# Projection matmuls regrouped around the delta rule's waits in a hybrid decoder layer

### What does this kernel compute?

```
proj = rms_norm(x) @ w_in                       # 1024 -> 4104 columns
r = retention(rq, rk, rv)                       # 4 heads of 64
d = gated_delta_rule(dq, dk, dv, decay, beta)   # 4 heads of 128:
    # A = I + strict(beta * (k k^T) * gamma);  solve A [u w] = rhs;  state scan
c = hgrn2(hq, 1 - f, hi, log f)                 # 4 heads of 64
h = x + concat(r, d, c) @ w_out
out = rms_norm(h + moe(rms_norm(h)))            # 32 experts, 2 for each token
```

### What does the change do?

Group 4's last two contraction steps, which stood behind the diagonal transposes, now run before the products `qk` and `kS`, in front of the wait for `A`. Two steps of group 5 stay behind the transposes. In level 4, one step of group 5 (k = 6) now runs in front of the wait for the HGRN pair, and one (k = 7) rather than two ends the level. No operation is added or removed. In the last tile there is no next tile, and these groups are empty.

```diff
                 each_head(4, khT, khT, "kk")
-                group(4, 4, 6)
+                group(4, 4, 8)
                 E.wait("gam", i)
                 each_head(0, khT, cy, "qk")
                 E.wait("gc", i)
                 each_head(5, khT, S, "kS")
                 E.wait("A", i)
                 diagonal_transposes()
-                group(4, 6, 8)
                 group(5, 0, 2)
 
                 for l in range(1, LEVELS):
...
                     if l <= 4:
+                        if l == 4:
+                            group(5, 6, 7)
 
                         E.wait("hKQ", i, l)
                         if l > 1:
                             E.wait("hatt", i, l - 1)
...
                     from_pairs((0,) if final else (0, 1))
                     if l <= 4:
-                        group(5, (2, 4, 5, 6)[l - 1], (4, 5, 6, 8)[l - 1])
+                        group(5, (2, 4, 5, 7)[l - 1], (4, 5, 6, 8)[l - 1])
```

### Where does the old version spend its time?

How to read it: one execution, slowest core, us unless ns; L and a number is a source line. 1 busy time by engine, 2 the same in 40 slices (tenths; PEclk the granted TensorE clock), 3 DMA queues, 4 the chain that set the end, 5 groups by cost and what they waited for, 6 DMA issues and landing times.

```text
span 1574.3 us, 37571 instructions
## 1 busy us (share of the span) xinstructions
PE 1458.9 (93%) x15114; PEld 912.2 (58%) x15114; DVE 692.5 (44%) x1951; ACT 464.2 (29%) x1315; POOL 246.9 (16%) x319
## 2 busy tenths in 40 slices
PE   7989999999999999999987489999999999999994
PEld 4555665656656656566555256666666666666651
DVE  1664773846737648477386731111111111111116
ACT  2831924527428245173271000001000000000002
POOL 0000001001000010010000032333333333333320
PEclk9999999999999999999986689999999999999997
DMA  9945655556456465574540549999999999999857
GB/s 374 393 149 178 232 167 202 168 180 223 165 187 210 155 211 166 173 254 140 194 175 1 200 167 391 368 360 353 357 357 356 357 372 356 357 357 357 341 205 309
DMA packets 57390, 402.20 MB, mean 255 GB/s; under 512 B 10376, under 2 KB 10568, under 8 KB 35440
## 3 DMA queue, kind: packets, MB, share of 16 engines
q1 hardware_dynamic: 42224, 363.72, 62.4%
q0 software_dynamic: 15104, 37.80, 6.4%
HBM read 380.87 MB, written 29.36 MB: 261 GB/s over the span
## 4 chain that ended last, share of the span: by engine, by line
PE 80%; DVE 11%; issue 4%; ACT 3%; DMA 2%; POOL 0%; DVEq 0%; SPq 0%; POOLq 0%; ACTq 0%
PE ps L778 24%; PE ps L550 23%; PE ps L796 11%; DVE big L1107 5%; PE duo L705 3%; PE ps L705 3%; PE ps L486 2%; PE ps L662 1%; PE duo L766 1%; DMA big<-in_w_in 1%; PE duo L512 1%; PE duo L504 1%; ACT xin L920 1%; PE ps L728 1%; PE duo L786 1%
## 5 line engine op out<-in xcount | busy, mean ns | idle before, releaser
L778 PE MATMUL ps<-big 128*32 128x256 f32 x6144 | 381.8, 382 | 8.3 <-DVE big L1107 2.1
L778 PEld LDWEIGHTS ps<-big 128*32 128x32 f32 x6144 | 254.4, 110 | 125.9 <-issue 61.2
L550 PE MATMUL ps<-big,xin 128*128 128x386 f32 (+1 forms) x672 | 272.7, 543 | 0.4 <-DMA big<-in_w_in 0.4
L550 PE MATMUL ps<-big 128*128 128x512 f32 (+2 forms) x608 | 210.6, 498 | 11.0 <-DMA big<-in_w_in 11.0
L796 PE MATMUL ps<-big 128*32 128x256 f32 x3072 | 182.4, 380 | 1.9 <-ACT big L1063 0.9
L1107 DVE TENSOR_TENSOR big<-big 128x256 f32<-128x256 f32 (+5 forms) x294 | 158.1, 561 | 57.6 <-ACT big L886 35.0
L1541 DVE SCALAR_TENSOR_TENSOR big<-big,ps 128x128 f32<-128x128 f32 x96 | 27.6, 288 | 343.8 <-ACT big L1059 340.6
L550 PEld LDWEIGHTS ps<-big,xin 128*128 128x128 f32 x672 | 122.7, 194 | 90.1 <-issue 48.9
L550 PEld LDWEIGHTS ps<-big 128*128 128x128 f32 x608 | 113.2, 192 | 88.4 <-issue 70.5
L796 PEld LDWEIGHTS ps<-big 128*32 128x32 f32 x3072 | 100.9, 110 | 73.3 <-issue 17.0
L1059 ACT ACTIVATE big<-ps 128x128 f32<-128x128 f32 x96 | 26.6, 277 | 380.4 <-remote 198.6
(11 more groups left out here) (255 smaller groups left out, 1537.6 us busy)
## 6 DMA issues: line engine op xcount, KB each, us to landing
big<-in_w_in SPq DMA_DIRECT2D x64, 1024.0 KB, 4.8
big<-in_w_gate SPq DMA_DIRECT2D x32, 2048.0 KB, 7.7
big<-in_w_up SPq DMA_DIRECT2D x32, 2048.0 KB, 12.7
big<-in_w_down SPq DMA_DIRECT2D x32, 2048.0 KB, 7.9
big<-in_w_in SPq DMA_DIRECT2D x64, 772.0 KB, 4.6
big<-in_w_in SPq DMA_DIRECT2D x32, 512.0 KB, 4.4
hn_rows<-big POOLq DMA_DIRECT2D x8, 1024.0 KB, 6.9
big<-y_rows SPq DMA_DIRECT2D x8, 1024.0 KB, 11.9
```

The costliest lines, as they stand in the source:

```text
L550: last = t_.matmul(ps[6 + n % 2][:, 0:w], x_src[:, k, :], wv[:, k % KH, :], start=k == 0, stop=k == KD - 1)
L778: last = t_.matmul(ps[GU[t]][TG * j:TG * (j + 1), 0:2 * HC], xT[:, k, TG * t:TG * (t + 1)], wgu[par][:, :, k, HC * j:HC * (j + 1)], start= ...
```

### What were the times without the change?

| | before |
|---|---|
| device time, median (lowest to highest) | 1517.15 us (1511.48 to 1518.59) |
| span of the profiled execution | 1574.3 us |
| TensorE busy | 1458.9 us (93%) |
| VectorE busy | 692.5 us (44%) |
| ScalarE busy | 464.2 us (29%) |
| mean granted TensorE clock | 0.964 |
| one tile of the mixer | about 103 us |

### What was predicted before the run?

In the changed stretch TensorE waits for the other engines, so truly filled waits shorten the tile. A likeliest 0.1 us loss and a 0.65 us gain make 0.55 us a tile, about 4 us in seven: 1513 us, range 1506 to 1519 us.

### What happened to the run time?

The edit saved 0.6% of the run time.

| | before | after |
|---|---|---|
| device time, median (lowest to highest) | 1516.92 us (1511.48 to 1518.59), 6 runs | 1507.71 us (1504.36 to 1509.25), 6 runs |
| ratio | | 0.994, 95% interval 0.9921 to 0.9958 |
| span of the profiled execution | 1574.3 us | 1507.7 us |
| TensorE busy | 1458.9 us (93%) | 1401.3 us (93%) |
| VectorE / ScalarE busy | 692.5 / 464.2 us | 691.2 / 462.7 us |

The change gains 9.2 us, 0.6%. The profiled execution of before was some 57 us longer than the timed ones, in the expert stage, which the change doesn't touch; so the two traces are compared in the mixer alone.

The account below looks back on a forecast made before the run.

Parts of the forecast that it names:

- the likeliest class: Whole kernel: a time within 0.5% of before, chance 0.69; faster by over 0.5% had 0.21.
- First step: Wait for A before the diagonal transposes: two steps moved there give nothing, likeliest a loss of 0.1 us a tile.
- Its share from ScalarE: Level 1: kS ends 1.4 us later, so ScalarE's exponentials slip about 0.5 us and the HGRN keys slip too.
- Second step: Wait of 0.86 us before the fourth HGRN pair: one 0.7 us step put there gains about 0.65 us.
- Third step: Sum of both moves: 0.55 us a tile, in seven tiles about 4 us.

Follow-up runs that it names:

- the second move alone: Kernel before, with only one step of group 5 put in front of the fourth HGRN pair, wait for A left: 1508.28 us, ratio 0.995.
- the first move alone: Kernel before, with only both steps of group 4 put in front of the wait for A: 1509.81 us beside 1515.98 us, ratio 0.996.

### Why was the prediction right in direction and short in size?

**The cause.** The change made the kernel 9.2 us faster (1516.92 to 1507.71 us, ratio 0.994), where 1513 us had been forecast, about 4 us faster; the time lay inside the range of 1506 to 1519 us, but the likeliest class, within 0.5%, did not come. Its main cause was not in the forecast: about 5.1 us are a clock that no longer falls. The other 3.7 us are shorter tiles (103.27 to 102.66 us, six times), and these come from the step put in front of the fourth HGRN pair. The clock: in the trace of before, TensorE's granted clock went from 1.00 to 0.50 (2.4 to 1.2 GHz) for some 3.4 us behind the 2.35 us wait for the delta rule's matrix in every second tile, and the same eight projection instructions took 4.56 us instead of 2.87 us there; in the trace after, where this wait is 1.04 us, it fell behind it in no tile of the loop. With the wait filled by 1.46 us of matmuls that nobody uses, and nothing moved, the kernel before got 6.1 us faster (ratio 0.996, 0.9945 to 0.9974) with tiles of the same length (103.25 us) and no fall behind the wait.

**First step, the two contraction steps in front of the transposes give nothing by themselves: right.** It was argued that TensorE would only wait for the level-1 HGRN keys instead, and that ScalarE would take up the later `kS` late, for a net loss of 0.1 us a tile. After the change a wait of 1.41 us for those keys stands where none was, ScalarE waits 0.93 us for `kS`, and the level's second product starts 4.84 us behind the transposes instead of 4.76 us, a loss of 0.08 us; with this move alone a tile takes 103.32 us instead of 103.27 us. Its share from ScalarE was also as argued: with `kS` put ahead of the two steps the wait for the keys is 0.92 us and the tile another 0.50 us shorter.

**Second step, one contraction step into the 0.86 us wait in front of the fourth pair gains about 0.65 us: right.** With this move alone the wait is 0.21 us and the tile 102.61 us, 0.66 us shorter.

**Third step, the sum: this failed.** The tile's sum of 0.55 us was good (0.61 us measured), but it was multiplied by seven and taken for the whole. A term was missing: what the 2.35 us wait costs behind itself, 1.69 us in every second tile. One traced tile was taken for all tiles, and it is one at the full clock; its neighbour, 104.97 us long instead of 103.27 us, was not measured against it.

**The tempting account is wrong.** The wait for the matrix shrank by 1.31 us; in seven tiles that would be 9.2 us, to the digit what was measured. But the move that shrank it, alone, leaves the tile 0.05 us longer than an undisturbed one of before. What agrees is a coincidence.

**What stays open.** The wait does not bring the fall each time: with the second move alone, the wait is still 2.34 us, and the traced execution (1503.96 us, its fastest) has no fall in the seven tiles of the loop, while its others reach up to 1513.80 us with a lower mean clock. So the second move seems to save the clock too, some of the time; that it does so by shifting when the wait comes is a guess that nothing here tested. The gains don't add: 6.2 us and 7.7 us alone, 9.2 us together, and how much of the clock each move saved in the kernel with both is not separated. For the shorter wait speak the four kernels that have it at about 1.04 us (the change, the first move alone, the unused matmuls, and the change with `kS` ahead), none of whose traces has a fall behind it in the loop, and the executions of the first move alone, which lie within 2.3 us. It is no full protection: the change's own trace has a fall in the first tile, behind the 1.98 us wait for the keys. Of before there is one trace only; that its other executions had such falls rests on their mean clock, 0.9630 in the eleven beside the experiments. Why the fall picks one tile and not its like was not tried.

### What carries over to other kernels?

Price a wait of TensorE not only by its length but by the clock behind it: compare the same instructions in successive passes of the loop, and where every second pass is longer, read the granted clock there. Work put into such a wait can pay even if its place on the path is given back at the next wait, as the unused matmuls show. And an engine behind the moved work, here ScalarE with `kS`, must get its input first: one line cut another 0.50 us from a tile.

### What did the runs show of the hardware that had not been expected?

A wait of 2.35 us, after TensorE had been busy nearly without a break, was followed about 1.5 us later by half the clock for about 3.4 us, although TensorE was busy again throughout: the clock fell while the engine worked, not while it waited. Before the change the wait of 1.65 us in the first tile was followed by the same, and after it the first tile's wait of 1.98 us for the keys. The Trainium skill, "TensorE: Matmul & The Clock Gate", section "HAM oscillation — how this bites in real kernels", says that waits between groups of matmuls can throw the engine back to the lower clock. The trace agrees with the two levels (1.00 and 0.50) and with a fall behind a wait. The waits in that section's example are longer, about 3 to 5 us. Here waits of 1.65 to 2.35 us were enough.

The length of the wait alone does not decide: from the second tile on, the fall struck every second tile of before, with the same wait of 2.35 us in front of each tile's transposes. The Trainium skill, on the page "TensorE: Matmul & The Clock Gate", section "Part 1: The HAM clock gate (the "warmup" mystery)", says of the rise of the clock at the start of sustained matmuls that its point varies from run to run of one kernel. No run here shows that for the fall; the six executions of the second move alone, 1503.96 to 1513.80 us with mean clocks of 0.966 to 0.963, show that the clock's cost differs between executions of one kernel.
